# Grouped gate products, paired decay products and rotary by DMA in a two-layer hybrid decoder step

## The diff under test

The gate weights lie in 32 columns without a gap, and the eight contraction steps of the gate product write to four 32-row groups of a bank, two steps each; ScalarE copies the four partial rows out, and a constant matrix (`gate_fold`) adds them in one more product, after the last slab tile. VectorE reads that product after `dfeat`. The second token shift stands ahead of the key norm's sums. The decay and in-context-rate products (`wa`) contract over 64 partitions instead of 128, the two kinds in turn, two features before and two after the third slab tile; the eight fillers at the point `wa` go to the point `bonus`. ScalarE takes the third and fourth slab tile earlier in its order, the fourth ahead of the table of logarithm and exponential. In the rotary embedding the product with `swap` is replaced by eight DMAs that exchange the 32-partition halves; the sign is in the sine table.

```diff
@@ -68,16 +68,11 @@
     same64 = (p[:, None] // 64 == p[None, :] // 64)
     c["sum64"] = same64
     c["mean64"] = same64 / 64.0
-    swap = np.zeros((P, P))
-    for m in range(P):
-        d = m % 64
-        swap[m + 32 if d < 32 else m - 32, m] = -1.0 if d < 32 else 1.0
-    c["swap"] = swap
     inv = (10000.0 ** (-np.arange(32, dtype=np.float32) / 32)).astype(np.float32)
     pos = np.concatenate([np.arange(SEQ), 4096 + np.tile(np.arange(TS), NB)]).astype(np.float32)
     ang = (pos[None, :] * inv[p % 32][:, None]).astype(np.float32)
     c["cos"] = np.cos(ang)
-    c["sin"] = np.sin(ang)
+    c["sin"] = np.where(p[:, None] % 64 < 32, -np.sin(ang), np.sin(ang))
     j, t = p[:, None], p[None, :]
     js, ts = j[:NS], t[:, :NS]
     seq_same = (js // TS == ts // TS)
@@ -130,6 +125,11 @@
     c["keep_d"] = np.tile(r64, (P, 1))
     c["ones"] = np.ones((P, 64))
     c["fold"] = (p[:, None] % NS == np.arange(NS)[None, :])
+    gate = np.zeros((P, 36))
+    for g in range(4):
+        for h in range(H):
+            gate[32 * g + h, h] = gate[32 * g + H + h, 32 + h] = 1.0
+    c["gate_fold"] = gate
     table, at, n = [], {}, 0
     for k, a in c.items():
         a = np.asarray(a, np.float32).reshape(P, -1)
@@ -353,7 +353,7 @@
             bk.layer()
             LN0, LN1, LN2, LN3 = range(3 * l, 3 * l + 4)
             N_ROW_DMAS = len(ROWS) + 2
-            N_SMALL_W = 11
+            N_SMALL_W = 10
             N_OUT1 = []
             def slab_read(sp, n):
 
@@ -449,7 +449,7 @@
             orow1, orow2 = prow, prow2
 
             graw = cols(tmp, region("tmp", NT), NT)
-            wgate = cols(tmp, region("tmp", 512), KC, 64)
+            wgate = cols(tmp, region("tmp", 512), KC, 64)[:, :, 0:NS]
             wax = cols(tmp, region("tmp", 512), 2, 2, P)
             wwa = cols(tmp, region("tmp", 512), 4, P)
             wg2 = cols(tmp, region("tmp", 256), 2, P)
@@ -699,7 +699,7 @@
             SPARE += [(n, None, nt, k) for n in range(7, 11) for nt in range(2) for k in range(KC)]
             HALF_DONE = {}
 
-            FILL_BONUS = KC
+            FILL_BONUS = 2 * KC
             FILL_OM, FILL_X, FILL_ST, FILL_SA = 2, 2, 2, 1
             FILL_4 = 4
             FILL_D = (4, 16, 8)
@@ -905,20 +905,34 @@
                     for u in (2, 3):
                         z_pair(pe, u)
                     gemm(3, (0, 1))
-                    x_product(pe, ("gates",), 0, [wgate[:, k, 0:36] for k in range(KC)])
+                    for part, c in HALVES:
+                        w = c.stop - c.start
+                        ps = bk.begin(pe, ("gates", "part", part), 4 + part)
+                        for k in range(KC):
+                            g = (k % 4) * NS
+                            ins = pe.matmul(ps[g:g + NS, :w], wgate[:, k, :], xTv[:, k, c], start=(k < 4), stop=(k >= 4), skip_group_check=True)
+                        bk.filled(ins, ("gates", "part", part))
                     pe.wait_ge(sig["kk2"], sig.at("kk2", 1))
                     if l == 0:
                         pe.wait_ge(sig["con"], 16)
                     for i in range(2):
                         product(pe, ("kk", i), i, lambda k: kks[:, i, :], [const("sum64")])
-                    gemm(3, (2,))
-                    spare_products(pe, "wa", KC, (3, 0))
+                    pe.wait_ge(sig["act_d"], sig.at("act_d", 1))
+                    for i in range(2):
+                        for part, c in HALVES:
+                            for a in range(2):
+                                r, key = slice(a * HD, a * HD + HD), ("wa", 2 * a + i, part)
+                                ps = bk.begin(pe, key, 4 + 2 * part + a)
+                                bk.filled(pe.matmul(ps[:, :c.stop - c.start], wwa[r, 2 * a + i, :], z(26)[r, c], start=True, stop=True), key)
+                        if i == 0:
+                            gemm(3, (2,))
                     pe.wait_ge(sig["act_d"], sig.at("act_d", 2))
-                    for i in range(4):
-                        product(pe, ("wa", i), i % 2, lambda k: z(26)[:, :], [wwa[:, i, :]])
                     for i in range(2):
                         product(pe, ("g2", i), i % 2, lambda k: z(27)[:, :], [wg2[:, i, :]])
                     gemm(3, (3,))
+                    for part in range(2):
+                        bk.given(pe, ("gates", "part", part))
+                    product(pe, ("gates",), 4, lambda k: graw, [const("gate_fold")])
                     spare_products(pe, "bonus", FILL_BONUS, (0, 1))
                     finish_half(pe, "bonus", (0, 1))
                     pe.wait_ge(sig["rk"], sig.at("rk", 1))
@@ -929,14 +943,6 @@
                     ps = bk.begin(pe, ("orow1",), 6)
                     bk.filled(pe.transpose(ps[:126, :P], oc1[:, :], ident), ("orow1",))
 
-
-                    def swap(i):
-                        f = (ZQ_B, ZK_B)[i // 2] + i % 2
-                        if i == 0:
-                            z_wait(pe, 11)
-                        for part, c in HALVES:
-                            ps = bk.begin(pe, ("swap", i, part), 5 + part)
-                            bk.filled(pe.matmul(ps[:, :c.stop - c.start], const("swap"), z(f)[:, c], start=True, stop=True), ("swap", i, part))
 
                     for T in range(5):
                         t0, n = TILES[T]
@@ -1086,21 +1092,18 @@
                                                         dpad[r, pr, a, 1, TS * b:TS * b + TS],
                                                         start=(pr == 0 and b == 0), stop=False, skip_group_check=True)
                             sig.up(ins, "Dstates")
-                            swap(0)
                             spare_products(pe, ("KS",), FILL_4, (0, 1))
                             bk.given(pe, ("KS",))
                             ps = bk.begin(pe, ("KSt",), 7)[:, 0:256].rearrange("p (q v) -> p q v", q=2)
                             for pr in range(2):
                                 ins = pe.transpose(ps[:NS, pr, :], Xm[:, 0, pr * NS:pr * NS + NS], ident)
                             bk.filled(ins, ("KSt",))
-                            swap(1)
                             spare_products(pe, ("KSt",), FILL_4, (0, 1))
                             bk.given(pe, ("KSt",))
                             ps = bk.begin(pe, ("SAs",), 7)[:, 0:256].rearrange("p (h v) -> p h v", h=H)
                             for h in range(H):
                                 ins = pe.matmul(ps[:n, h, :], DmT[:n, h, :n], CV[:n, h, :], start=True, stop=True)
                             bk.filled(ins, ("SAs",))
-                            swap(2)
                             spare_products(pe, ("SAs",), FILL_4, (0, 1))
                             bk.given(pe, ("SAs",))
                             pe.wait_ge(sig["Dstates"], sig.at("Dstates", 1))
@@ -1112,7 +1115,6 @@
                                     ins = pe.matmul(o, SAn[:NS, 2 * pr + a, :], BM[:NS, 2 * pr + a, 1, :NS],
                                                     start=False, stop=True, skip_group_check=True)
                             bk.filled(ins, ("os",))
-                            swap(3)
                             for pr in range(2):
                                 ps = bk.begin(pe, ("sts", pr), 4 + pr)
                                 for a in range(2):
@@ -1424,14 +1426,11 @@
                     sig.up(tt(z(ZG_C, 2), X2, T28, ALU.mult), "yC")
 
 
-                    v.wait_ge(sig["small_w"], sig.at("small_w", 16 * N_SMALL_W))
-                    drain(v, ("gates",), graw_rows)
-
+                    token_shift(1)
+                    v.wait_ge(sig["zs"], sig.at("zs", 2))
                     for i in range(2):
                         drain(v, ("kk", i), lambda ps, c: ts(kks[:, i, c], ps, 1.0e-24, None, ALU.max))
                     sig.up(v.memset(sm[:, 81:82], 0.0), "ss")
-                    token_shift(1)
-                    v.wait_ge(sig["zs"], sig.at("zs", 2))
 
                     bk.given(v, ("wa", 1, 0))
                     bk.given(v, ("wa", 1, 1))
@@ -1462,6 +1461,8 @@
                     v.wait_ge(sig["rk"], sig.at("rk", 1))
                     tt(z(ZR_D, 2), z(ZR_D, 2), T28, ALU.mult)
                     sig.up(tt(z(ZK_D, 2), z(ZK_D, 2), X1, ALU.mult), "dfeat")
+                    v.wait_ge(sig["small_w"], sig.at("small_w", 16 * N_SMALL_W))
+                    drain(v, ("gates",), graw_rows)
                     for i in range(2):
                         drain(v, ("bonus", i), lambda ps, c: tt(X5[:, i, c], ps, z(ZV_D + i)[:, c], ALU.mult))
                     bk.take(v, ("orow1",))
@@ -1469,10 +1470,11 @@
 
 
                     def rope(i):
-                        f = (ZQ_B, ZK_B)[i // 2] + i % 2
-                        drain(v, ("swap", i), lambda ps, c: tt(rows[4][:, c], ps, const("sin")[:, c], ALU.mult))
+                        f, other = (ZQ_B, ZK_B)[i // 2] + i % 2, z((16, 28)[i // 2] + i % 2)
```

(25 more changed lines are left out.)

## What the kernel has to compute

```python
z = x @ P['w_in']
mq, mk, mv, mo, mi, mf, rq, rk, rv, rg, gx, gg, wz = jnp.split(z, splits, axis=-1)
hm, ... = _mlstm(hd(mq), hd(mk), hd(mv), mi + P['mlstm_b_i'], mf + P['mlstm_b_f'], C0, n0, m0)  # mi, mf: 4 gate columns each
ro, R1 = _retention(_rotary(hd(rq), pos), _rotary(hd(rk), pos), hd(rv), R0)
...
def _rotary(x, pos):
    ...
    x1, x2 = x[..., :half], x[..., half:]
    return jnp.concatenate([x1 * cos - x2 * sin, x2 * cos + x1 * sin], axis=-1)

def _rwkv7(z, shift0, S0, mu, w0, w2, a0, a2, g2, k_k, k_a, r_k, lnx_g, lnx_b):
    zs = z + (zprev - z) * mu                              # token shift
    r, k, v, zw, za, zg = jnp.split(zs, [...], axis=-1)
    logw = -jax.nn.softplus(-(w0 + jnp.tanh(zw) @ w2)) - 0.5
    decay = jnp.exp(-jnp.exp(logw))
    a = jax.nn.sigmoid(a0 + za @ a2)
    g = jax.nn.sigmoid(zg) @ g2
    kk = hd(k * k_k)
    kk = kk / jnp.maximum(jnp.sqrt(jnp.sum(kk * kk, -1, keepdims=True)), 1e-12)
    ...
```

## The kernel as it stood

| what | value |
|---|---|
| time, median of 3 runs | 2326.5 us (2323.17 to 2328.3) |
| profiled execution, its own time | 2329.03 us |
| profiled execution, span | 2327.0 us |
| TensorE matmul busy (PE) | 2271.5 us, 98% of the span |
| TensorE weight load busy (PEld) | 1667.7 us, 72% |
| VectorE busy (DVE) | 1101.0 us, 47% |
| ScalarE busy (ACT) | 433.4 us, 19% |
| GpSimd busy (POOL) | 117.4 us, 5% |
| mean granted TensorE clock | 0.981 of full |

### Its profile

How to read it: one execution, slowest core, us unless ns; L and a number is a source line. 1 busy time by engine, 2 the same in 40 slices (tenths; PEclk the granted TensorE clock), 3 DMA queues, 4 the chain that set the end, 5 groups by cost and what they waited for, 6 DMA issues and landing times. The chain is left out here.

```text
span 2327.0 us, 32199 instructions
## 1 busy us (share of the span) xinstructions
PE 2271.5 (98%) x13518; PEld 1667.7 (72%) x13518; DVE 1101.0 (47%) x1965; ACT 433.4 (19%) x913; POOL 117.4 (5%) x208
## 2 busy tenths in 40 slices
PE   7999999999999999999999999999999999999997
PEld 5877775646865888888887777655478568888885
DVE  5652234635434544675165422446454254437643
ACT  2331222121121212000022321220213112220000
POOL 0111101100000000000002111000001000000000
PEclk9999998989999999999999999989999999999998
DMA  7121103343434122222242111134245422223221
GB/s 263 66 72 39 38 2 96 109 136 145 181 127 145 37 73 99 83 73 73 73 129 73 37 39 38 39 98 121 84 181 182 144 91 73 73 73 103 78 73 39
DMA packets 137646, 215.08 MB, mean 92 GB/s; under 512 B 35496, under 2 KB 69600, under 8 KB 137376
## 3 DMA queue, kind: packets, MB, share of 16 engines
q1 hardware_dynamic: 135200, 208.84, 26.4%
q10 hardware_dynamic: 2304, 4.20, 0.5%
HBM read 198.43 MB, written 14.58 MB: 92 GB/s over the span
## 5 line engine op out<-in xcount | busy, mean ns | idle before, releaser
L724 PE MATMUL psum<-xT,ring 128*128 128x256 f32 (+1 forms) x768 | 225.0, 420 | 0.1
L2242 PE MATMUL psum<-tmp 128*128 128x272 f32 x768 | 181.3, 393 | 0.0
L2242 PEld LDWEIGHTS psum<-tmp 128*128 128x128 f32 x768 | 146.1, 190 | 30.2 <-issue 0.4
L724 PEld LDWEIGHTS psum<-xT,ring 128*128 128x128 f32 x768 | 134.7, 192 | 40.0 <-issue 12.5
L677 PE MATMUL psum<-xT,ring 128*128 128x256 f32 (+1 forms) x512 | 121.9, 398 | 3.4 <-ACT xT L320 1.6
L721 PE MATMUL psum<-ring,ext 128*128 128x512 f32 x256 | 121.4, 619 | 0.0
L2343 PE MATMUL psum<-big,ring 128*128 128x256 f32 (+1 forms) x512 | 118.5, 393 | 0.1
L677 PEld LDWEIGHTS psum<-xT,ring 128*128 128x128 f32 x512 | 97.9, 193 | 24.7 <-issue 2.9
L2661 PE MATMUL psum<-ring,big 128*128 128x512 f32 x256 | 115.6, 605 | 0.0
L824 PE MATMUL psum<-ring,big 128*128 128x512 f32 x256 | 111.9, 594 | 0.0
L2343 PEld LDWEIGHTS psum<-big,ring 128*128 128x128 f32 x512 | 97.1, 190 | 20.1 <-DMA ring<-in_w_down 0.6
(11 more groups left out here) (498 smaller groups left out, 3640.9 us busy)
## 6 DMA issues: line engine op xcount, KB each, us to landing
ring<-in_w_down SPq DMA_DIRECT2D x16, 2048.0 KB, 8.0
ring<-in_w_in SPq DMA_DIRECT2D x14, 2048.0 KB, 8.3
ring<-in_w_up SPq DMA_DIRECT2D x14, 2048.0 KB, 7.8
big<-in_cache_mem_k SPq DMA_DIRECT2D x16, 1024.0 KB, 7.1
ring<-in_xa_wk SPq DMA_DIRECT2D x4, 2048.0 KB, 8.1
ring<-in_xa_wv SPq DMA_DIRECT2D x4, 2048.0 KB, 10.6
ring<-in_w_out SPq DMA_DIRECT2D x4, 2048.0 KB, 10.1
ring<-in_xa_wq SPq DMA_DIRECT2D x4, 2048.0 KB, 8.2
```

What stands on the lines that cost most here:

```text
L724: ins = pe.matmul(bank[:, :c.stop - c.start], wring[:, n % 2, k, i * P:(i + 1) * P], xTv[:, k, c], start=(k == 0), stop=(k == KC - 1))
L2242: ins = pe.matmul(ps[:, :HT], left[:, k, :], right[:, k, :], start=(k == 0), stop=(k == KH - 1))
```

## Measured

New time over old: 0.9957, so close to no change.

The changed kernel takes 2315.92 us (median of 4 runs, 2312.17 to 2316.09) against 2326.24 us: a ratio of 0.9957, 95% interval 0.9945 to 0.9969, or 10.3 us less between the medians (10.0 by the ratio). The profiled execution has a span of 2314.2 us (before: 2327.0).

A forecast was written before the change was run, and what follows sets the result against it. The prediction took TensorE, 98% busy, to bound the whole span. Its terms summed to 6.7 us a layer, 13 in two, less 1 for clock lost after the wait: 2314 us, range 2302 to 2322.

The forecast's parts named there:

- the rotary's price: Rotary embedding: four swap products cost about 4.7 us a layer on TensorE; removing them should leave 3.4 us saved.
- fillers slide into the slow spell: Rotary stage: without swap products, filler products move into the slow-clock stretch, so 3.4 of about 4.7 us a layer remain.
- the overlap of small products: Feature stage: four gate products run at once, 7.7 to 2.0 us plus 1.0 fold; paired decay products, 3.8 to 1.9.
- the new wait: After fillers and bonus, about 164 us, TensorE's next transpose waits until 167 for a bank VectorE empties after the features.
- of some 7.5 us saved there, about 3.3 reach the end: Feature stage: of about 7.5 us TensorE gains before its next transpose, only about 3.3 shorten the run.
- two dates, 167 against 170.1: Feature stage: TensorE's next transpose after fillers and bonus should go at 167 us, against 170.1 before the change.
- took off one for that clock: Whole run: 1 us subtracted from the 13 us gain of two layers, for clock lost after TensorE's wait for the bank.

## Afterwards

### Why the prediction was right in direction and near in size, and which step missed

The forecast was 2314 us, 2302 to 2322; measured were 2315.92 us, 10.3 us less than before.

**The main cause** of the measured gain is TensorE work removed from the fifth token tile, where the rotary's swap products ran on an engine that was never idle there. The kernel before was measured again beside the experiments, at 2324.95 us, and their differences are worked out from the ratios to it. With the rotary part alone the kernel took 2317.69 us, 7.9 us less than before (ratio 0.9966); with only the other parts of the change it took 2324.2 us, 1.6 us less and not clear of zero (0.9983 to 1.0002); and with unread products of the same size put back beside the DMAs the changed kernel took 2322.64 us, 6.5 us more than without them.

**Right: the rotary's price.** The forecast was that 3.4 us a layer would remain of about 4.7 us of swap products. The rotary part alone brought 7.9 us in two layers, 3.9 each, and the fifth tile became 3.4 and 5.0 us shorter in the traces. The length of the tile times its granted clock, an estimate of what it would take at full clock, fell from 32.2 and 32.1 us to 28.8 in both layers, 3.4 and 3.3 us: what goes beyond that in the second layer is the length of a half-clock spell. The step that fillers slide into the slow spell holds too: after some 4 us of products with four moving columns the granted clock fell to about half, with or without the swap products. Before, the first swap product paid for it (2.18 us for one of about 1.1); after, eight filler rows took 4.21 us instead of about 2. The exchange DMAs of the first layer were issued at 282 to 288 us, landed some 9 us after their issue, and were first read at 324.6: no wait.

**Right in the main: the overlap of small products.** The grouped gate product was expected to fall from 7.7 us a layer to 2.0, with 1.0 for the fold; it fell from 7.5 to 2.04, with 1.11. The forecast had read this from the output projection, where 64 rows of 594 ns took 7.3 us, as a quarter of one after another; by these figures it is a fifth. The decay pairs were expected to fall from 3.8 us to 1.9 and took 2.4.

**Right in kind: the new wait.** The forecast named it: the transpose of the shift rows would find its bank still full of gate rows, from about 164 to 167 us. It came, 3.65 us long in each layer, from 162.9 to 166.6 in the first, in a trace that reached this stage 1.5 us earlier than the one before.

**Missed: the term "of some 7.5 us saved there, about 3.3 reach the end".** The forecast's own terms add up to 6.6 us (4.7 at the gates, 1.9 at the decay products), not 7.5, and its two dates, 167 against 170.1, to 3.1. Counted from the start of the gate product, TensorE was 5.8 us ahead of before at the start of the bonus products, the last ones ahead of that transpose: the decay pairs gave less, and the last slab tile waited 1.02 us for ScalarE instead of 0.55. The key norm's exponential, which the features wait for, came 2.6 us earlier on that count, where the forecast had 3.8 (4.2 us on the clock of the span, of which 1.5 were the head start). So the wait took 3.65 of the 5.8 us. In the first layer the clock then fell to 0.56, so that 0.5 us were left in that layer and 1.7 in the second at the first score products: 2.1 for both, where the forecast had 6.6 and took off one for that clock. The rotary's 7.9 us, against 6.8 forecast, made up for a part, but that difference is well within the interval of the run (4.9 to 10.9 us): that the sum was off by two microseconds only is partly luck.

With the gate rows read in the 6.5 us in which VectorE waited for the key norm's exponential, and nothing else moved, the wait shrank to 1.58 us, now for the features, and the kernel took 2310.84 us, 5.3 us less than the changed one. So much of the gain of the gate and decay products was there and was hidden by where one reader stood.

### What to carry to other kernels

On an engine that is always busy, work taken out pays only up to the first place where it then overtakes its partners: list, at the point where it would arrive early, every bank and signal it needs there, and who releases each. A read that is put late in an engine's order because its result is needed late still holds the buffer it reads; put it into that engine's idle time. Packed products kept the length of one row here and ran 3.7 times as fast in four 32-column groups (7.52 to 2.04 us) and 1.6 times in two 64-row groups (3.8 to 2.4 us).

### What the runs showed of the hardware

The granted clock answered the same 3.65 us wait of TensorE in two ways: it was 0.56 of full over the next 3.4 us in the first layer, and 1.00 in the second. In the run with unread products put back the wait was as long, and the clock behind it was 0.56 in the first layer and 0.50 in the second. It also fell to half behind a stretch in which TensorE was all but fully busy, with 128 rows of four moving columns each in about 4 us. A window of the changed kernel right behind that stretch (length, TensorE's busy time and rows, granted clock, share of the DMA engines, GB/s):

```profile
327.45:331.40 3.95, 3.95 (x9) 0.50 0.00 0
```

The Trainium skill, page "TensorE: Matmul & The Clock Gate", section "What's actually happening", has two states of the clock, 1.2 and 2.4 GHz. The trace agrees: 0.50 of full in this window, 1.00 from 169.99 to 180.00 us. Spells of this kind made a stage that the change does not touch 2.3 us longer or shorter from layer to layer (117.2 or 119.5 us for the same 714 rows), so a single trace can't price one stage closer than that; several runs can, and the length multiplied by the granted clock came closer here (28.8 us in both layers for the fifth token tile of the changed kernel).
